# A shorter start of a routed expert stage, seven modulation pages in other stages, and a scatter in fp32r

### What is the reference?

```python
mod = silu(c) @ w_ada + b_ada                       # the columns are shifts, scales and gates
v = modulate(rmsnorm(h, g_norm_ffn), sh2, sc2)
g_logits = t @ w_rg + b_rg                           # t: the 256 tokens of v
g_sel = argmax(softmax(g_logits))
e_logits = (t @ w_re + b_re)[group g_sel]
top_p, top_i = top_k(softmax(e_logits), 2)
for e in range(32):
    hid = silu(t @ w_gate[e]) * (t @ w_up[e])
    out = out + combine[:, e:e + 1] * (hid @ w_down[e])
h = h + gt2 * out
...
m  = split(silu(c) @ mod_w[i] + mod_b[i], 9)         # tokens, i = 0, 1
mc = split(silu(c_ctx) @ mod_w[i] + mod_b[i], 9)     # context, i = 0 alone
```

### What does the change do?

Modulation pages: the expert stage takes 25 instead of 32, the attention mixer 5 instead of 1, and the last feed-forward pass 3 instead of none. Which vectors a page of the context's pass is summed for is now given apart for the sum and for the product, and two pairs of pages change places there.

Scatter: the slot's sum is kept as an fp32r high part (copied by ScalarE) and an fp32r low part (VectorE, in the first unit of the next slot, behind the page sum of that unit), and the one-hot matrix is fp32r. Each tile takes two fp32r products instead of one in fp32.

From norm to first product: the logits are computed with the router's weights as the stationary operand, copied and turned; VectorE has fewer small steps; the first page is split in two halves, and the first product begins when the first half of it and of the tokens is there.

```diff
-for ... (("moe", NEXP), ("ctx_ff", FF_UNITS), ("ff00", FF_UNITS), ("mixer", 1), ... ("cin", 6)):
+for ... (("moe", 25), ("ctx_ff", FF_UNITS), ("ff00", FF_UNITS), ("mixer", 5), ... ("cin", 6), ("ff11", 3)):
...
-MOD_UNITS = [_u for _u in range(36) if _u % 9 != 0]
+MOD_UNITS = [_u for _u in range(36) if _u % 10 not in (0, 4, 7)]
...
-        ET = reg(9088, 2, S)
-        OS = reg(9600, D)
+        ET = RR[:, 9088:9600].rearrange("p (a t) -> p a t", a=2)
+        OSH, OSL = RR[:, 9600:9600 + D], RR[:, 2048:2048 + D]
...
-                ("ctx_ff", FF_UNITS, "yc", "acc_ctx", ((1, (1,)), (2, (1,)), (FF_UNITS - 4, (1,)), (1, (1,)))),
+                ("ctx_ff", FF_UNITS, "yc", "acc_ctx", ((1, (ONE, BOTH)), (1, (BOTH, ONE)), (1, (ONE, BOTH)), (1, (BOTH, ONE)),
+                                                            (2, (BOTH, BOTH)), (1, (ONE, BOTH)), (1, (ONE, ONE)),
+                                                            (1, (BOTH, ONE)), (1, (BOTH, BOTH)), (1, (ONE, BOTH)))),
...
-                ("ff11", FF_UNITS, "y", "acc_11", ((2, ()), (FF_UNITS - 2, ())))):
+                ("ff11", FF_UNITS, "y", "acc_11", ((2, (ONE, ONE)), (2, (ONE, ONE)), (FF_UNITS - 4, ())))):
...
 # SyncE, the pages of the attention mixer
+                    behind = {PA["proj_a"] + 1: 0, PA["proj_a"] + 2: 1, PA["proj_b"] + 1: 2, PA["proj_b"] + 3: 3}
                     for p in range(PA["proj_a"], PA["ff01"]):
                         page(p)
-                    mod_page(MOD_AT["mixer"])
+                        if p in behind:
+                            mod_page(MOD_AT["mixer"] + behind[p])
+                    mod_page(MOD_AT["mixer"] + 4)
...
 # TensorE, logits
-                    for t in range(TB):
-                        last = mm(ps[:, t * 64:t * 64 + NG + NEXP], XS[:, k, t * P:(t + 1) * P], WRT[:, k, :],
-                                  start=(k == 0 and t == 0), stop=(k == KD - 1), skip_group_check=True)
+                    last = mm(ps[0:NG + NEXP, 0:S], WRT[:, k, :], XS[:, k, :], start=(k == 0), stop=(k == KD - 1),
+                              skip_group_check=True)
+            def turn_logits():
+                ps = opened(pe, "rtt")
+                for t in range(TB):
+                    last = nc.tensor.transpose(ps[:, t * 64:t * 64 + NG + NEXP], LGT[:, t * P:(t + 1) * P],
+                                               IDENT[0:NG + NEXP, 0:NG + NEXP])
...
-                mm(ps[:, 0:NG], TRI, OH[:, 0, :], start=True, stop=True, skip_group_check=True)
-                mm(ps[:, NG:2 * NG], TRI, OH[:, 1, :], start=True, stop=False, skip_group_check=True)
+                mm(ps[:, 0:2 * NG], TRI, OH.rearrange("p t g -> p (t g)"), start=True, stop=False, skip_group_check=True)
...
 # TensorE, scatter
+            def to_tokens(ps, j, r):
+                for b in range(2):
+                    k = 2 * r + b
+                    mm(ps[:, b * S:(b + 1) * S], OSH[:, k * P:(k + 1) * P], ET[:, j % 2, :], start=True, stop=False,
+                       skip_group_check=True)
+                    last = mm(ps[:, b * S:(b + 1) * S], OSL[:, k * P:(k + 1) * P], ET[:, j % 2, :], start=False, stop=True,
+                              skip_group_check=True)
+                return last
             def scatter(j, r):
                 if r == 0:
-                    pe.wait_ge(s_os, 2 * (j + 1))
+                    pe.wait_ge(s_osl, 2 * (j + 1))
                     pe.wait_ge(s_auxd, 2 * (j + 2))
                 else:
                     pe.wait_ge(s_scd, 4 * j + r)
-                for b in range(2):
-                    last = mm(PS[SPARE][:, b * S:(b + 1) * S], OS[:, (2 * r + b) * P:(2 * r + b + 1) * P], ET[:, j % 2, :],
-                              start=True, stop=True, skip_group_check=True)
-                last.then_inc(s_sct, 1)
+                to_tokens(PS[SPARE], j, r).then_inc(s_sct, 1)
...
 # TensorE, first product, and the down product of a slot's first unit
                 if (u, part) == (0, 0):
-                    pe.wait_ge(s_xl, 2)
-                pe.wait_ge(*low_done(u, part))
+                    pe.wait_ge(s_xl, 1)
+                    pe.wait_ge(sem("expert_first_half_low"), 1)
+                else:
+                    pe.wait_ge(*low_done(u, part))
...
                 for k in range(KD):
+                    if (u, part, k) == (0, 0, KD // 2):
+                        pe.wait_ge(s_xl, 2)
+                        pe.wait_ge(*low_done(u, part))
...
                 if u % NE8 == 0 and u:
-                    pe.wait_ge(s_os, 2 * (u // NE8))
+                    pe.wait_ge(s_osl, 2 * (u // NE8))
...
 # TensorE, attention mixer
             value(VA_AT[0], opened(pe, "va0", 1), YC, s_page)
+            mod_product(MOD_AT["mixer"])
             for q in range(2):
                 linear(QA_AT[q], opened(pe, "qa", q), Y)
+            mod_product(MOD_AT["mixer"] + 1)
...
             turned2(3)
+            mod_product(MOD_AT["mixer"] + 2)
             value(PA["proj_b"] + 4, opened(pe, "vb0", 0), Y, None)
             value(PA["proj_b"] + 4, opened(pe, "vb0", 1), YC, s_page)
             value(PA["proj_b"] + 5, opened(pe, "vb1x"), Y, s_tile)
+            mod_product(MOD_AT["mixer"] + 3)
...
 # ScalarE
             gathered_hi(0, 0)
+            act.wait_ge(*expert_in(0, 0))
+            for half in range(2):
+                cols = slice(half * PAGE // 2, (half + 1) * PAGE // 2)
+                f(PAIRH[0][:, 0, cols], expert_raw(0, 0)[:, cols], ACT.Copy)\
+                    .then_inc(s_mhi if half else sem("expert_first_half_high"), 1)
             gathered_hi(0, 1)
-            expert_split(0, 0)
...
 # VectorE, routing
+            free(v.tensor_copy(LGT, filled(dve, "rt")[0:NG + NEXP, 0:S]), "rt")
...
-            link(v.tensor_copy(e1, many))
-            link(v.tensor_tensor(e1[:, 1:NG], many[:, 1:NG], many[:, 0:NG - 1], ALU.add))
-            link(v.tensor_copy(end, e1))
-            link(v.tensor_tensor(end[:, 2:NG], e1[:, 2:NG], e1[:, 0:NG - 2], ALU.add))
+            link(v.tensor_tensor(e1p, pad[:, 1:3 + NG], pad[:, 0:2 + NG], ALU.add))
+            link(v.tensor_tensor(end, e1p[:, 2:2 + NG], e1p[:, 0:NG], ALU.add))
...
-            link(v.tensor_scalar(gid, gid, NG - 1.0, float(NE8 * UNIT_PAGES), ALU.min, ALU.mult))
-            link(v.tensor_scalar(gid, gid, float(PAGE_AT["moe"]), None, ALU.add))
+            link(v.tensor_scalar(gid, gid, float(NE8 * UNIT_PAGES), float(PAGE_AT["moe"]), ALU.mult, ALU.add))
...
 # VectorE, expert stage
+            def out_low(j):
+                if j:
+                    dve.wait_ge(s_sct, 4 * j)
+                for n in range(2):
+                    half = slice(n * 512, (n + 1) * 512)
+                    dve.wait_ge(s_os, 2 * j + n + 1)
+                    v.tensor_tensor(OSL[:, half], PS[n][:, :], OSH[:, half].bitcast(f32), ALU.subtract).then_inc(s_osl, 1)
...
             gathered_lo(0, 0)
+            cols = slice(0, PAGE // 2)
+            dve.wait_ge(sem("expert_first_half_high"), 1)
+            v.tensor_tensor(PAIRL[0][:, 0, 0:KD // 2].rearrange("p k n -> p (k n)"), expert_raw(0, 0)[:, cols],
+                            PAIRH[0][:, 0, cols].bitcast(f32), ALU.subtract).then_inc(sem("expert_first_half_low"), 1)
...
                     mod_sum(MOD_AT["moe"] + k, vectors)
                     mod_take(MOD_AT["moe"] + k - 1, 0, len(vectors))
+                if j and e == 0:
+                    out_low(j - 1)
```

More of the change, by code:

```diff
@@ L78 @@
 MOD_AT, _n = {}, 0
-for _name, _c in (("first", 8), ("gates", 13), ("moe", NEXP), ("ctx_ff", FF_UNITS), ("ff00", FF_UNITS),
-                  ("mixer", 1), ("ff01", FF_UNITS), ("ff10", FF_UNITS), ("cin", 6)):
+for _name, _c in (("first", 8), ("gates", 13), ("moe", 25), ("ctx_ff", FF_UNITS), ("ff00", FF_UNITS),
+                  ("mixer", 5), ("ff01", FF_UNITS), ("ff10", FF_UNITS), ("cin", 6), ("ff11", 3)):
     MOD_AT[_name] = _n
@@ L85, with mod_at @@
 MOE_ADA = (FIN + 16) // 2 - MOD_AT["moe"]
+MOD_SWAP = {}
+for _a, _b in ((0, 8), (2, 9)):
+    MOD_SWAP[MOD_AT["ctx_ff"] + _a], MOD_SWAP[MOD_AT["ctx_ff"] + _b] = MOD_AT["ctx_ff"] + _b, MOD_AT["ctx_ff"] + _a
+def mod_at(m):
+    return MOD_SWAP[m] if m in MOD_SWAP else m
 MOE_PAGES = NEXP * UNIT_PAGES
@@ L88 @@
 NUNIT = GSLOTS * NE8
-MOD_UNITS = [_u for _u in range(36) if _u % 9 != 0]
-assert len(MOD_UNITS) == NEXP
+MOD_UNITS = [_u for _u in range(36) if _u % 10 not in (0, 4, 7)]
+assert len(MOD_UNITS) == MOD_AT["ctx_ff"] - MOD_AT["moe"]
+assert MOD_AT["ctx_ff"] + 6 == (MOD0 + 40) // 2 and 2 * MOD_AT["ff11"] >= MOD1 + 64
 def build(nc, pages, mpages, acts, vecs, mbias, small):
@@ L154, in build @@
         ST = sb("ST", [P, 32])
+        with nc.sbuf_tensor("RR", [P, 11008], f32r) as RR:
+            pass
         R = sb("R", [P, 11008])
@@ L185, in build @@
         RW = reg(8192, 8, 80)
+        LGT = reg(2048, S, parts=NG + NEXP)
         EM = reg(8832, TB, P)
-        ET = reg(9088, 2, S)
-        OS = reg(9600, D)
```

(115 more changed lines are left out.)

8 lines of the change are left out of this document (2 added, 6 removed).

### What did one profiled run look like?

One profiled execution on the slowest core, in us unless ns is written; L12 is line 12 of the kernel. 1 busy time (PEld: TensorE's weight loads), 2 busy tenths in 40 slices (PEclk: granted clock), 3 DMA queues, 4 the chain that ended last, 5 costly groups with the idle time before them and its releaser, 6 DMA issues.

```text
span 2071.3 us, 34705 instructions
## 1 busy us (share of the span) xinstructions
PE 1976.6 (95%) x13854; PEld 1780.4 (86%) x13854; DVE 981.7 (47%) x2149; ACT 827.7 (40%) x873; POOL 1379.1 (67%) x321
## 2 busy tenths in 40 slices
PE   6999799999999999999999999899999999999998
PEld 4879766677676799999999768689999999999998
DVE  6766453567676354345335243453335334642112
ACT  4443344444434554334434333343344334434332
POOL 5727078778778677787775412277776776766884
PEclk9999899999999999999999999999999999999999
DMA  8636299989998656665664302156665565554542
GB/s 354 227 121 265 100 359 365 372 343 377 360 382 334 257 204 227 241 243 217 250 236 167 123 27 96 45 220 244 242 236 200 237 236 229 221 187 160 184 182 82
DMA packets 67407, 473.80 MB, mean 229 GB/s; under 512 B 8064, under 2 KB 9184, under 8 KB 10208
## 3 DMA queue, kind: packets, MB, share of 16 engines
q1 hardware_dynamic: 65344, 466.82, 59.0%
q10 hardware_dynamic: 1952, 5.44, 0.7%
HBM read 471.18 MB, written 1.05 MB: 228 GB/s over the span
## 4 chain that ended last, share of the span: by engine, by line
PE 49%; issue 23%; POOL 18%; DMA 5%; DVE 2%; ACT 1%; SPq 0%; POOLq 0%; ACTq 0%; DVEq 0%
POOL W L606 15%; PE bank L675 11%; PE bank L677 11%; PE bank L676 11%; PE bank L1146 4%; DMA raw<-in_pages 4%; PE bank L681 2%; PE bank L683 2%; PE bank L682 2%; POOL YC L657 2%; POOL W L657 1%; PE bank L709 1%; PE bank L700 1%; PE bank L1055 1%; DMA mraw<-in_mpages 1%
## 5 line engine op out<-in xcount | busy, mean ns | idle before, releaser
L606 POOL TENSOR_TENSOR W<-raw,W 128x2048 fp32r<-128x2048 f32 x220 | 1013.9, 4613 | 528.9 <-ACT W L1436 528.8
L675 PE MATMUL bank<-YH,W 128*128 128x256 f32 x1936 | 551.2, 285 | 1.4 <-POOL W L606 1.1
L677 PE MATMUL bank<-YH,W 128*128 128x256 f32 x1936 | 547.7, 283 | 0.0
L676 PE MATMUL bank<-YL,W 128*128 128x256 f32 x1936 | 547.6, 283 | 0.0
L1436 ACT ACTIVATE W<-raw 128x2048 fp32r<-128x2048 f32 x220 | 420.2, 1910 | 300.6 <-PE bank L677 274.6
L675 PEld LDWEIGHTS bank<-YH,W 128*128 128x128 f32 x1936 | 371.1, 192 | 4.2 <-POOL W L606 1.5
L676 PEld LDWEIGHTS bank<-YL,W 128*128 128x128 f32 x1936 | 371.3, 192 | 0.4 <-issue 0.2
L677 PEld LDWEIGHTS bank<-YH,W 128*128 128x128 f32 x1936 | 371.2, 192 | 0.0
L1763 DVE SCALAR_TENSOR_TENSOR bank<-mraw,CA,bank 128x256 f32<-128x256 f32 x702 | 331.5, 489 | 20.3
L1860 DVE TENSOR_TENSOR bank<-bank,SIL 128x256 f32<-128x256 f32 x110 | 47.6, 432 | 574.6 <-ACT SIL L1455 574.6
L675 PE MATMUL bank<-HH,W 128*128 128x256 f32 x880 | 249.4, 283 | 0.4 <-DVE HL L1862 0.4
(11 more groups left out here) (348 smaller groups left out, 3130.9 us busy)
## 6 DMA issues: line engine op xcount, KB each, us to landing
raw<-in_pages SPq DMA_DIRECT2D x299, 1024.0 KB, 4.9
mraw<-in_mpages SPq DMA_DIRECT2D x98, 1024.0 KB, 7.0
R<-in_pages SPq DMA_DIRECT2D x24, 1024.0 KB, 6.3
XR<-in_pages SPq DMA_DIRECT2D x17, 1024.0 KB, 6.3
R<-in_mpages SPq DMA_DIRECT2D x4, 1024.0 KB, 16.4
HT<-in_acts ACTq DMA_DIRECT2D x1, 1024.0 KB, 14.2
CT<-in_mpages SPq DMA_DIRECT2D x1, 1024.0 KB, 19.4
raw<-in_mpages SPq DMA_DIRECT2D x1, 1024.0 KB, 25.2
```

The source lines that it names most:

```text
L606: nc.gpsimd.tensor_tensor(WL[:, p % SLOTS, :], raw[:, p % SLOTS, :], WH[:, p % SLOTS, :].bitcast(f32), ALU.subtract).then_inc(s_lo, 1)
L675: mm(out, w[0], x[0], start=start, stop=False, skip_group_check=True)
L676: mm(out, w[0], x[1], start=False, stop=False, skip_group_check=True)
L677: return mm(out, w[1], x[0], start=False, stop=stop, skip_group_check=True)
```

### How long did it take before?

| what | value |
|---|---|
| median of 3 runs | 2065.35 us (2065.02 to 2066.21) |
| profiled execution, its own time | 2073.07 us |
| its span in the profile | 2071.3 us |
| TensorE matmuls busy | 1976.6 us (95%) |
| GpSimd busy | 1379.1 us (67%) |
| VectorE busy | 981.7 us (47%) |
| ScalarE busy | 827.7 us (40%) |
| mean DMA rate over the span | 229 GB/s |
| DMA rate, 300 to 350 us of the span | 383 GB/s, the DMA engines 0.98 busy |
| DMA rate, 500 to 550 us | 369 GB/s, 0.94 busy |
| DMA rate, 1190 to 1240 us (attention mixer) | 27 GB/s, 0.07 busy |
| first expert product | at 256.2 us of the span |

### Did it help?

About level: a run takes 0.46% less time than it did.

The median went from 2066.21 us (2061.33 to 2067.45, 7 runs) to 2056.86 us (2055.02 to 2060.51, 7 runs). The ratio is 0.9954, 95% interval 0.9942 to 0.9966: 9.5 us less, interval 7.0 to 12.0. The forecast was 17 us less, so the direction was right, and the time lies inside the range, near its upper end.

The account below looks back on a forecast made before the run. TensorE was taken to pace the expert stage, with DMA not far behind. The terms 5.5 + 7.8 + 2 + 4 + 3.5 - 6 gave 17 us less: 2048.5 us, range 2038 to 2059.

Parts of the forecast that it names:

- The scatter: Expert stage: fp32r steps cost 0.48 us instead of 0.97 us, saving 7.8 us over 16 steps.
- the last group: End of the expert stage: scattering in fp32r there saves 2 us more.
- The lows behind the page sum: Expert stage: VectorE makes the low parts after the unit's page sum, expected before the next unit's down product.
- The waits for split pages: Expert stage: seven megabytes less in the queue takes back about 4 of TensorE's 10.4 us of waits.
- What paces the expert stage: Expert stage: TensorE sets the pace, waiting only 10.4 us for split pages out of 450 us; DMA not far behind.
- The moved pages: Seven modulation pages leave the expert stage: 5.5 us of products saved there, their products elsewhere cost 3 us.
- 6 us given back: Outside the expert stage: moved products 3 us, six second vectors in the context pass 2 us, attention-stage waits 1 us.
- The way to the first product: Before the first expert product: some 3.5 us saved by the first half page; turned logits gain little at low clock.
- The sum: Whole kernel: 5.5 + 7.8 + 2 + 4 + 3.5 - 6 = 17 us less.
- The strongest way to the other side: Attention page sums cost 4 us each, lows delay each group's first down product 2 us, DMA paces expert stage: 2070 us.

### Why was the prediction right in its direction and too large in its size?

The main cause of the measured 9.5 us (7.0 to 12.0) is that TensorE has less to do in the expert stage and begins it earlier. Against the second of two traces of the unchanged kernel, whose own time is the nearer one to the median, the first down product comes 4.1 us earlier, the stage is 9.8 us shorter (431.3 to 421.5 us from first to last down product), and 3.5 us are given back behind it, with the 1.55 us of the last scatter already counted in. In the stage, seven products of modulation pages (7 x 0.79 = 5.5 us) and 16 scatter steps (16 x 0.39 = 6.2 us) leave 11.7 us less work, and TensorE's waits are 1.5 us longer (15.9 against 14.4 us). With the scatter alone, and all page loads in place, they were 22.8 us; that it is the seven loads fewer that keep them down in the whole change is likely, but not shown. Timed alone against the kernel before, the shorter way to the first product brought 2.9 us (0.2 to 5.8), the seven moved pages 3.1 us (0.8 to 5.4), and the fp32r scatter 3.5 us (1.2 to 5.6). That their sum is 9.5 us as well is in part luck: each is uncertain by over 2 us, and they share the runs of the kernel before.

**The scatter was the most mis-sized term.** The prediction took 7.8 us from its 16 steps and 2 us from the last group, 9.8 us in all; alone it brought 3.5 us. The smaller part of the miss is the price of the work. A step went from 0.95 to 0.56 us, where the prediction had 0.97 and 4 x 0.12 = 0.48 us: the first fp32r product of a step takes 0.20 us up to the start of the next, not 0.12 us. That makes 6.2 us in the stage, and the last group gave 1.55 us, together 7.8 us. The larger part is that only 3.5 us (1.2 to 5.6) of these 7.8 us came through. In the trace with the scatter alone, TensorE waits 4.0 us for the low parts of the slot's sum, for which the prediction had nothing, and 2.5 to 3.2 us longer for split pages. The Trainium skill, in "FP8 and Floating Point Precision", section "TensorE Precision Notes", states that true fp32 takes four passes through the array; it also states, in "TensorE: Matmul & The Clock Gate", section "Back-to-back issue gap", 262 cycles for 256 columns at the full clock. An estimate from these two is 4 x 0.109 = 0.44 us for an fp32 product and 0.87 us for a step of two; the trace agrees, as the two instructions of such a product start 0.22 us apart, 0.43 us for a product and 0.86 us for a step. For the fp32r products the same figure of 0.109 us agrees with the 0.12 us in this trace.

**The lows behind the page sum.** The prediction said that the low parts of the slot's sum, which VectorE makes behind a page sum, would come in time for the next down product. They did not quite: TensorE waited 1.9 us for them in the whole change and 4.0 us with the scatter alone. With the page sums kept out of three of the four units concerned, this wait vanished from the trace, and the kernel, at 0.9994 (0.9980 to 1.0008) of the time before, was not faster than with them. So the wait is seen, but a cost of it in the time is not shown.

**The waits for split pages.** The prediction took 4 of their 10.4 us back for seven megabytes less in the queue. In the traces they are 9.3 us with the whole change and 8.9 us with the moved pages alone, against 10.4 and 9.7 us in the two traces of the unchanged kernel: 0.4 to 1.5 us less.

**What paces the expert stage.** The prediction said that TensorE does, with DMA not far behind. The runs bear out the pair and not TensorE alone. With only DMA relieved, by cutting seven page loads to 1/32, all of TensorE's work in place, the kernel was 6.0 us faster (2.9 to 9.1); a stream that set the pace alone would have given 7.1 MB at 363 GB/s, 20 us. How those 6.0 us arose is not shown, as the waits for split pages fell by 1.5 to 2.2 us only. With only TensorE relieved, by the scatter, 3.5 us of 7.8 us came through. With both relieved, 9.8 us of 11.7 us came through in the traces of the stage.

**The moved pages.** The prediction had 5.5 us of products, 4 us of waits, and 6 us given back, 3.5 us net; alone they brought 3.1 us. The sum held because two misses cancelled, which is luck. The products were right (7 of 0.79 us); the waits fell by 0.8 to 1.5 us instead of 4 us; and from the end of the stage to the middle of the tokens' first pass 3.3 us were given back, with in the attention mixer nothing that stands out of its spread (228.5 and 230.5 us in the two traces of the unchanged kernel, 229.3 us with the pages alone, 229.8 us with the whole change, each from the norm ahead of it to the norm behind it).

**The way to the first product.** The prediction had 3.5 us, from the first half page, and nothing from the logits, since they would stay at the low clock. Alone this part brought 2.9 us, and in the whole change the first product came 5.9 us earlier. The half page was sized well: from the first gather to the first product the way went from 10.3 to 7.0 us, part of it since the half of the tokens is enough too. The clock was the step that it had wrong. At the lower of its two levels (1.2 of 2.4 GHz) a piece of the turned logits takes 0.43 us; with 2 x 0.22 + 14 x 0.43 = 6.5 us by an estimate, as the first two came ahead of the fall, they would have gained next to nothing on the 6.67 us before. But the granted clock rose at 235.5 us, with six pieces still to come at 0.22 us each, and the logits took 5.30 us. Before, the clock stayed at the lower level for 17.1 us from 232 us on; after, for 3.4 us from 232 us, then not until 242 us, and the turned tokens took 0.15 us a piece instead of 0.22 us. The earlier first product was followed by 4.5 us of new waits, for pages split by VectorE and GpSimd, where 4.3 us had been waited ahead of it before, and by the first down product 3.3 us were left.

**The sum.** With the terms as these traces show them, 5.5 us of products, 7.8 us of scatter, 0.4 to 1.1 us of waits for split pages, 3.3 to 4.1 us at the start, less 1.9 us for the lows and 3.3 us given back up to the middle of the tokens' first pass, the change comes to 12 to 13 us instead of 17 us. The timed 9.5 us (7.0 to 12.0) are less still, and the rest is not assigned to a cause.

**The strongest way to the other side** was that page sums in the attention mixer cost 4 us each, that lows delay a down product by 2 us in each group, and that the stage stays at the pace of DMA. Of this only the delay by the lows is seen, at most 0.9 us in one place in the whole change.

### What carries over to other kernels?

Price a piece of work up to the point where the work behind it runs at its usual distance again: up to the next start alone, an fp32 scatter step seemed to cost 0.76 us, while 0.19 us of it lay behind that start. Work taken from an engine is not yet time gained: 7.8 us less for TensorE gave 3.5 us (1.2 to 5.6), as waits took its place. Where two engines are both within a few per cent of the pace, a rule for one of them alone misprices a relief of the other (6 us here, 2.9 to 9.1, where the rate of the stream said 20 us), so test the parts alone. And take a second trace of the unchanged kernel before a difference of two traces is explained: here it would have been 18 us, of which 8 us were the kernel's own spread.

### What was not expected of the hardware?

Two profiled executions of one kernel on the same inputs differed by 7.8 us in span, 6.3 us of them in one stage of about 435 us; the granted clock was at its lower level for 13.7 us of that stage in one and for 3.4 us in the other, and the DMA rate in one stretch of 60 us was 363 against 381 GB/s. Eight products of 256 columns for the logits, instead of 16 of 36 columns in the same place, go with an earlier rise of the clock: TensorE was busy almost all the time in both, and the clock stood at its upper level from 235.5 to 242.3 us, where it had stayed at the lower one before. In the two traces with the turned logits the lower level lasted 3.4 us there, in the six others 17.1 to 20.5 us. It is this rise that made the logits shorter (5.30 against 6.67 us); why the clock rose is not shown.
